# Expert weights as 2 MB transfers, and another order of places and products in the first quad

**Profiler page.** One profiled execution on the slowest core, in us unless ns is written; L12 is line 12 of the kernel. 1 busy time (PEld: TensorE's weight loads), 2 busy tenths in 40 slices (PEclk: granted clock), 3 DMA queues, 4 the chain that ended last, 5 costly groups with the idle time before them and its releaser, 6 DMA issues.

```text
span 1538.3 us, 20280 instructions
## 1 busy us (share of the span) xinstructions
PE 1285.5 (84%) x8528; PEld 720.8 (47%) x8529; DVE 399.8 (26%) x1021; ACT 269.6 (18%) x700; POOL 54.1 (4%) x94
## 2 busy tenths in 40 slices
PE   7999999999975767766799999999998766766654
PEld 4766887544431322321276678766353322332311
DVE  4142633532101101100133446246221101101003
ACT  3342422020100001000044434212110000000001
POOL 1300000000000000000022010000000000000000
PEclk9999999999998988988999999999999879888888
DMA  9503435989999999999962042578999999999994
GB/s 331 162 1 110 172 117 184 420 339 426 416 426 427 426 427 426 427 426 427 408 219 83 32 150 100 181 272 341 410 423 427 426 427 426 427 426 426 427 424 163
DMA packets 99535, 488.78 MB, mean 318 GB/s; under 512 B 9520, under 2 KB 15600, under 8 KB 51952
## 3 DMA queue, kind: packets, MB, share of 16 engines
q1 hardware_dynamic: 94976, 476.48, 76.0%
q0 software_dynamic: 4464, 10.93, 2.4%
HBM read 484.48 MB, written 2.89 MB: 317 GB/s over the span
## 4 chain that ended last, share of the span: by engine, by line
PE 56%; DMA 33%; SPq 8%; DVE 3%; issue 1%; ACT 0%; POOL 0%; DVEq 0%
PE bank L984 54%; DMA arena<-in_w_e_gate 12%; DMA ring<-in_w_e_down 8%; DMA ring<-in_w_e_up 7%; SPq L773 5%; DMA arena<-in_w_e_up 5%; SPq L839 2%; PE bank L1034 2%; DMA ring<-in_w_in 1%; DVE arena L2095 0%; DVE arena L1983 0%; DVE x_sb L1992 0%; ACT xT L1591 0%; DVE small L2415 0%; DVE arena L2015 0%
## 5 line engine op out<-in xcount | busy, mean ns | idle before, releaser
L984 PE MATMUL bank<-arena 128*32 128x512 f32 (+12 forms) x2696 | 483.8, 524 | 114.3 <-DMA arena<-in_w_e_up 25.5
L984 PE MATMUL bank<-ring,arena 128*32 128x512 f32 (+4 forms) x1376 | 341.9, 653 | 2.7 <-ACT arena L1920 2.7
L984 PEld LDWEIGHTS bank<-arena 128*32 128x32 f32 (+4 forms) x2696 | 185.5, 136 | 319.9 <-issue 306.5
L984 PE MATMUL bank<-ring,xT 128*32 128x128 f32 (+5 forms) x1536 | 236.8, 363 | 1.3 <-ACT xT L1591 1.1
L984 PE MATMUL bank<-xT,ring 128*128 128x288 f32 x768 | 191.8, 407 | 0.0
L984 PEld LDWEIGHTS bank<-ring,xT 128*32 128x32 f32 (+1 forms) x1536 | 121.3, 137 | 100.4 <-issue 89.8
L984 PEld LDWEIGHTS bank<-xT,ring 128*128 128x128 f32 x768 | 143.7, 190 | 37.9
L984 PE MATMUL bank<-cst,arena 128*32 128x512 f32 x144 | 84.7, 744 | 60.5 <-DMA arena<-in_w_e_up 22.8
L984 PEld LDWEIGHTS bank<-ring,arena 128*32 128x32 f32 (+1 forms) x1376 | 86.7, 130 | 43.3 <-issue 34.1
L984 PE MATMUL bank<-arena,x_sb 128*128 128x128 f32 (+1 forms) x768 | 99.7, 282 | 1.4 <-DVE arena L2315 0.8
L984 PEld LDWEIGHTS bank<-arena,x_sb 128*128 128x128 f32 (+1 forms) x768 | 90.5, 190 | 19.7 <-issue 13.0
(11 more groups left out here) (228 smaller groups left out, 864.7 us busy)
## 6 DMA issues: line engine op xcount, KB each, us to landing
arena<-in_w_e_gate SPq DMA_DIRECT2D x68, 1024.0 KB, 25.1
arena<-in_w_e_up SPq DMA_DIRECT2D x62, 1024.0 KB, 26.2
arena<-in_w_e_down SPq DMA_DIRECT2D x58, 1024.0 KB, 26.2
ring<-in_w_e_up SPq DMA_DIRECT2D x48, 1024.0 KB, 26.5
ring<-in_w_e_gate SPq DMA_DIRECT2D x44, 1024.0 KB, 26.3
ring<-in_w_e_down SPq DMA_DIRECT2D x42, 1024.0 KB, 26.5
ring<-in_w_in SPq DMA_DIRECT2D x32, 1024.0 KB, 10.0
lb<-in_w_e_gate SPq DMA_DIRECT2D x14, 1024.0 KB, 25.9
```

What stands on the lines that cost most here:

```text
L984: return pe.matmul(out, lhsT, rhs, start=first, stop=last, skip_group_check=True)
```

**Timings so far.**

| | before |
|---|---|
| time, median of 3 | 1542.57 us (1540.57 to 1545.1) |
| profiled execution: time | 1540.09 us |
| profiled execution: span | 1538.3 us |
| TensorE busy | 1285.5 us (84%) |
| VectorE, ScalarE busy | 399.8 us (26%), 269.6 us (18%) |
| DMA, mean over the span | 318 GB/s, 488.78 MB |
| chain that ended last, by engine | TensorE 56%, DMA 33%, SyncE's queue 8%, VectorE 3% |

**Task.**

```python
for i in range(DEPTH):                                   # 2 layers
    x = layernorm(DN_ALPHA * x + merged @ w_out, ln1)    # dense part, router input
    # every token: 2 of 32 experts, weights wts
    h = silu(xb @ w_e_gate[e]) * (xb @ w_e_up[e])        # 1024 -> 512, twice
    out = h @ w_e_down[e]                                # 512 -> 1024
    moe_out = sum over a token's experts of wts * out
    ple_term = sigmoid(x @ w_ple_gate) * (ple @ w_ple)
    x = layernorm(DN_ALPHA * x + moe_out + ple_term, ln2)
```

**Patch.** Quads 1 to 7 load an expert's matrix as one transfer of 2 MB into two neighbouring places (a unit), except the last quad's down matrices. Only the first half's semaphore is signalled for a unit, so `arrived` waits on `SIGNAL_OF`. The pair of `MASK_SLOT` and `LB_SLOT` isn't contiguous and is still loaded as two pieces. The area of the sums (`acc`) becomes a place for one gate piece of quad 0, and `early_pieces` goes from 12 to 13. The places of quad 0 are listed by hand, and those of later quads are given out in units, by the matrix after which they come free. In quad 0 the up products follow the gate products directly (after the transposed choice `ST0`), and the plain products `plain(0, 1)` and `plain(1, 0)` move behind the up products and behind the down products; ScalarE and VectorE take their parts in the same order. The place of the turned tokens is no longer used for pieces, but serves as a spare place for further passes.

```diff
@@ expert_jobs
-    j = [(("G",), 0)] + plain(0, 1, 2, 3) + ([(("ST0",), 4)] if g == 0 else []) + [(("U",), 1)] + plain(1, 0, 7, 0)
+    j = [(("G",), 0)] + ([(("ST0",), 4)] if g == 0 else []) + [(("U",), 1)] + plain(0, 1, 2, 3)
...
-    j += [(("Y", 0), 5), (("Y", 1), 6)] + plain(0, 0, 7, 0) + plain(1, 1, 1, 2) + plain(1, 2, 3, 4) + combine
+    j += [(("Y", 0), 5), (("Y", 1), 6)] + plain(1, 0, 1, 2) + plain(0, 0, 7, 0) + plain(1, 1, 3, 4) + plain(1, 2, 5, 6) + combine
...
+def in_units(k):
+
+    return QUAD * 6 <= k < (QUADS * 6 - 2) * QUAD
+
 def expert_slots(dense):
 
     free = [dense[k % RING] for k in range(len(PIECES) - RING, len(PIECES))]
-    wo, pl, pg = free[0:3], free[3], free[4:8]
-    turns = [(0, MASK_SLOT)] + [(1, i) for i in range(RING, RING + ARENA_SLOTS)] + [(1, LB_SLOT)]
-    turns += [(2, i) for i in wo] + [(2.5, LNW_SLOT)]
-    first_g, first_y = 3, 7
-    turns += [(first_y + 1.2, i) for i in pg[0:2]] + [(first_y + 1.5, i) for i in [pl] + pg[2:4] + [XT_SLOT]]
-
-    out = []
-    for k in range(QUADS * len(MOE_PIECES)):
-        half = first_g + k // QUAD
-        turns.sort()
-        free_at, i = turns.pop(0)
-        assert free_at < half
-        out.append(i)
-        if i != LNW_SLOT:
-            turns.append((half, i))
+    pairs = [(i, i + 1) for i in range(0, RING, 2)]
+    early = next(p for p in pairs if set(p) <= set(free[0:3]))
+    a = RING
+    gate = [a, a + 2, a + 4, a + 6, a + 1, a + 3, a + 5, ACC_SLOT]
+    up = [a + 8, MASK_SLOT, a + 9, LB_SLOT, a + 7] + free[0:3]
+    out = gate + up + [LNW_SLOT] + gate[0:7]
+    turns = [(2, (a + 8, a + 9)), (2, (MASK_SLOT, LB_SLOT)), (2, early)] + [(3, (i, i + 1)) for i in range(a, a + 8, 2)]
+    turns += [(3.5, p) for p in pairs if p != early]
+    for m in range(3, 3 * QUADS):
+        units = []
+        for e in range(QUAD):
+            turns.sort()
+            free_at, unit = turns.pop(0)
+            assert free_at < m + 1
+            units.append(unit)
+        turns += [(m + 1, unit) for unit in units]
+        out += [unit[h] for h in range(2) for unit in units]
     return out
...
-        dense = sorted(range(RING), key=lambda i: last[i])
-    return slots, fills, before
+        dense = [0, 6, 1, 7, 2, 3, 4, 5]
+    return slots, signals, fills, before
...
-                early_pieces = ARENA_SLOTS + 2
+                early_pieces = ARENA_SLOTS + 3
...
+                def load_unit(k):
+
+                    first, second = [layer * LAYER_PIECES + len(PIECES) + i for i in (k, k + QUAD)]
+                    if SIGNAL_OF[second] == SLOT_OF[second]:
+                        load_expert(k)
+                        load_expert(k + QUAD)
+                        return
+                    g, i = divmod(k, len(MOE_PIECES))
+                    w, h, e = MOE_PIECES[i]
+                    await_slot(first)
+                    await_slot(second)
+                    i = SLOT_OF[first]
+                    to = ring[:, i * SLOT:(i + 2) * SLOT] if i < RING else carve(FIRST_SLOT + (i - RING) * SLOT, 2 * SLOT)
+                    src = experts[w][g * QUAD + e:g * QUAD + e + 1, :, :, :].rearrange("e p h n -> p e (h n)")
+                    sp.dma_start(to.unsqueeze(1), src).then_inc(ring_full[i], 16)
...
-                    if k not in ks:
+                    if in_units(k):
+                        if k // QUAD % 2 == 0:
+                            load_unit(k)
+                    elif k not in ks:
                         load_expert(k)
...
@@ TensorE, quad 0 (ScalarE and VectorE likewise)
                     if g == 0:
-                        plain(0, 1)
                         pe.wait_ge(selw_out, QUADS * layer + 1)
                         transpose_choice((layer, "ST0"))
                     first_layer("U", 1)
                     if g == 0:
-                        plain(1, 0)
+                        plain(0, 1)
...
                     if g == 0:
+                        plain(1, 0)
                         plain(0, 0)
```

**After the run.** New time over old: 1.0015, so close to no change.

The changed kernel takes 1544.63 us (median of 19 runs), beside 1541.88 us for the kernel before (19 runs; the 1542.57 us ahead is the median of the first three): a ratio of 1.0015, 95% interval 1.0008 to 1.0021. It is slower by 0.15%, or 2.75 us, where the forecast of 1534.5 us was some 8 us under the time before.

The account below looks back on a forecast made before the run. Expert weight transfers were taken to bound the kernel. 5 us from the early piece and 1 us per layer from places made 7 us, plus about 1 us from 2 MB transfers: 1534.5 us, range 1525 to 1542.

Parts of the forecast that it names:

- TensorE decides the release near 319 us: Dry DMA stretch at 300 to 320 us: TensorE's dense work sets its end; one early 1.05 MB piece saves 2.5 us per layer.
- All of it lies on the path: Claim that the early piece's gain, 2.5 us per layer and 5 us in all, shortens the kernel in full.
- Places come free sooner by the new order of products: At 320 to 340 us, earlier up products free places sooner; shortfall worth 1.7 us, counted as 1 us per layer.
- The cost of pairs: Places given out in pairs from quad 1 on: no loss counted in the forecast sum, only named as a risk.
- 2 MB transfers count about 1 us: Expert weight loads: same bytes at a rate already at share 1.01; larger rows counted as about 1 us gained.
- The rival: Paired places release over 29 us late, queue runs dry: 1 us in each of 14 quads, 1549 us; slower overall 0.13.
- Changes its waits and not the end: TensorE gets both halves of a matrix at once: its waits change, the end does not; no time counted.

**Why the prediction was wrong.**

The main cause of the outcome is a dry stretch of the transfer queue between quad 0 and quad 1, which places given out in pairs lengthened. From 360 to 400 us the changed kernel moves 343 and then 315 GB/s where the kernel before moved 427 and 406, 8.2 us of transfer in layer 0, and much the same in layer 1. With all transfers of 1 MB and the same first quad, pairs in place of single places took the kernel from 0.9984 to 1.0049 of the time before, 10.0 us. The early piece with the new first quad brought 2.5 us (0.9984) and larger transfers 5.2 us (1.0049 to 1.0015), which leaves the 0.15% that was measured; each of these amounts is uncertain by 2 to 3 us. That TensorE's work sets the length of the stretch was tried by leaving 6 us of it ahead of the refill out of each layer: the changed kernel fell from 1544.63 to 1532.91 us; the kernel before, without the same products, changed by 0.1% only.

- **TensorE decides the release near 319 us, and an earlier piece shrinks the dry stretch there by 2.5 us a layer: right.** The release stayed (319.47 and 319.60 us), and 300 to 340 us gained 2.7 us.
- **"All of it lies on the path": the step that failed.** The forecast took the transfers as running freely from 340 us on. They were full only until the next refill. The kernel before has filled all its places (45 pieces of 1 MB in the layer) by 378 us, and gets none back until quad 1's gate products, at 392.29 us, at a time that TensorE's unbroken work on quad 0 sets. Its 406 GB/s from 380 to 400 us already showed a queue that ran out just as it was refilled. What is started earlier only runs out earlier. With the early piece and single places the kernel took 0.9984 of the time before: the first stretch gained 2.9 us, and the one before 400 us lost 2.3 us of them.
- **Places come free sooner by the new order of products, worth 1 us a layer between 320 and 340 us: did not come.** Quad 1's first gate weights were issued sooner, at 332.34 instead of 337.37 us, but the shortfall lies ahead of that, right behind the release: 320 to 325 us moved 293 GB/s before and 275 after, and 320 to 340 us went from 390 to 385.
- **The cost of pairs stood at nothing in the sum, beside the same step.** The place of the turned tokens is gone, so 44 pieces' worth instead of 45 are issued ahead of the refill (2.5 us). And a pair needs both halves of the gate products, so the refill comes at 396.18 us, not 392.29 (3.9 us). These two make 6.4 us, and the 2.7 us that the queue was ahead come on top: 9.1 us by the count, 8.2 us by the stretches. The ring pairs mix weights of different plain products, so three of the four wait for the last of these, and nothing is issued from 351 to 376 us. That splits the dry time in two (292 and 223 GB/s in the two stretches of 5 us from 370 to 380 us, 174 and 216 in those from 390 to 400). By the count it adds nothing, since neither the weights issued ahead of the refill nor its time hang on it.
- **2 MB transfers count about 1 us: mis-sized.** Issued as two of 1 MB in the same places, the kernel took 1.0049 of the time before instead of 1.0015: they are worth about 5 us. The steady rate was 430 GB/s with 2 MB transfers and 426 with the halves (427 in the kernel before). From 427 to 430 over some 360 us a layer is 0.7% or 2.5 us.
- **The rival, a release that lags more than the 29 us that the other places last: right in kind, wrong in place.** It was priced as 1 us in each of 14 later quads. Those stay at a DMA share of 1.00 or 1.01; it came once per layer, at 8 us, behind the quad whose plain products keep TensorE longest.
- **"Changes its waits and not the end", of TensorE that gets both halves at once: not so in layer 0.** There the kernel before ends on the last down matrix, which lands at 759.81 us, and 3.9 us of products. In the kernel after, the chain leaves the transfers at 742.32 us, with an up matrix, and nearly all of the 24 us to the layer's last product is TensorE's. What that costs was not measured.

For layer 0 the sum is 2.7 us gained at the first release, 8.2 us lost at the second, 2.5 us gained by the rate: 3.0 us slower, and layer 1's first products begin 2.4 us later (771.13 against 768.69 us). In layer 1 the transfers lose as much again, and a part of it came back by luck. The ends of the two chains, before and after:

```profile
1498.45 16.62 DMA ring<-in_w_e_down
1515.12 5.50 PE bank L984 x20
```

```profile
1502.00 18.32 DMA ring<-in_w_e_down
1520.36 3.88 PE bank L1023 x20
```

From layer 1's first products to the landing it is 746.4 us before and 749.2 us after, 2.8 us more. The same 20 products behind it took 5.50 us before, at a mean granted clock of 0.72 (1515 to 1521 us), and 3.88 us after, at 1.00; the kernel before has both values, for the same 20 took 3.88 us at the end of its layer 0. So over both layers the span grew by 3.6 us in the profiled executions, and the median by 2.75 us.

How the 8 us of the second stretch divide between the lost place and the wait for both halves was counted from the issues, and not run one by one.

**What to carry to other kernels.**

A dry stretch of a queue is worth filling only up to the next point at which the queue waits for something else, so before a transfer is moved ahead, follow the places forward: how much has been issued when they are all full, how long that lasts at the steady rate, and when the next place comes free. A stretch just under the full rate (406 of 427 GB/s here) can mark such a point. Larger transfers can pay by rate and lose more by places, since a double place is free only when its later half is, so the two are to be timed apart.

**What was not expected of the hardware.**

- Queued loads had a little rate left although the DMA share read 1.01. With rows of 16 KB per partition instead of 8 KB the steady rate from 410 to 700 us went from 426 to 430 GB/s at the same share with the same places, and the packets of the execution from 99537 to 78511. The pages of the profile for the changed kernel and for the one that loads the same units in halves:

```profile
DMA packets 78511, 488.78 MB, mean 317 GB/s; under 512 B 7184, under 2 KB 13264, under 8 KB 49616
```

```profile
DMA packets 99537, 488.79 MB, mean 315 GB/s; under 512 B 9521, under 2 KB 15601, under 8 KB 51953
```

  There are 146 transfers of 2 MB, and 21,026 packets fewer are 144 per transfer: 128 rows and 16 small ones, under 512 B (2337 fewer of these). The Trainium skill, "DMA: Bandwidth & Descriptors", section "Where 436 GB/s comes from", gives 435.2 GB/s as the ceiling of the ports into SBUF. As an estimate from that page, 427 leaves 1.9% and 430 leaves 1.2%; the trace agrees as far as long stretches go: none of 290 us moves more than 430 GB/s. Single stretches of 20 us read up to 437 (1105 to 1125 us of the changed kernel with the seven products left out), and that one reads 431 when it is 1 us wider at each end.
- TensorE's granted clock fell with the change at no cost to the transfers: 0.89 before and 0.81 after from 410 to 700 us, a mean over its two levels of 1.2 and 2.4 GHz. Both halves of a matrix now come together, and from 460 to 725 us the engine's longest wait for a transfer was 10.3 us instead of 6.2 us; that this is the reason was not tried. The size of a transfer is not: with the same units loaded in halves the clock was 0.81 too. The DMA share was 1.01 in all three.
